# Normed input for the FFN panels from the third pair on, and split buffers at three distances

## What was changed

The raw input with its two shift columns moves to a tile `raw` of its own, rows 258 long, and is used by the first two pairs of panels of an FFN. During these pairs VectorE and ScalarE make the normed, modulated input in `u`, whose rows are now 256 long. From the third pair on the matmuls take `u`: 256 columns, no scaling behind them, silu straight from the bank, and one product of gate and up. The mixers keep using `u`. A tile of 32 elements now follows each split buffer, where one followed all three. The diff:

```diff
--- before.py
+++ after.py
@@ -60,13 +60,13 @@
 OUT_ORDER = (4, 6, 8, 10, 0, 2)
 HIDDEN_BLOCKS = 6
 PAIRS = FC // 2
+RAWS = 2
 PLACES = HIDDEN_BLOCKS // 2
 
 NEG = -1e30
 SLOT = 2048
 RAW_SLOTS = 4
 SPLIT_SLOTS = 3
-U_ROW = 384
 AHEAD = 2
 MERGE_BLOCKS = 2
 
@@ -455,14 +455,28 @@
         for i in range(1, PAIRS + 1):
             if (n, l, i) == ("1", 0, 2):
                 self.loads.append(("constants_second",))
-            if i < PAIRS:
+            if i < RAWS:
+                self.normed(n, l, at, 3 * i - 3)
+                self.pair("wg" + n, l, i)
+                self.normed(n, l, at, 3 * i)
+                self.pair("wu" + n, l, i)
+                self.normed(n, l, at, 3 * i + 3)
+            elif i < PAIRS:
                 self.pair("wg" + n, l, i)
                 self.pair("wu" + n, l, i)
             else:
                 self.ready(*(("mix", l, 3 * DC) if n == "1" else ("ffn1", l + 1, 0) if l + 1 < DEPTH else
                              ("final", DEPTH, 0)))
                 self.hold = True
-            self.run(self.accumulate("wd" + n, l, i - 1))
+            down = self.accumulate("wd" + n, l, i - 1)
+            next(down)
+            if i < RAWS:
+                self.normed(n, l, at, 3 * i + 6)
+            self.run(down)
+
+    def normed(self, n, l, at, first):
+
+        self.add("normed", "ffn" + n, l, at, range(first, min(first + 3, DC)), range(max(first - 3, 0), min(first, DC)))
 
     def accumulate(self, name, l, i):
         self.use((name, l, i))
@@ -671,8 +685,11 @@
         self.pairs = self.new_ring([both[1], both[0]])
         self.scores, self.turned = self.new_ring(banks[4:6]), self.new_ring(banks[6:8])
         self.raw = self.new_ring([self.tile(f"weights{i}", [P, SLOT]) for i in range(RAW_SLOTS)])
-        self.split = self.new_ring([self.tile(f"weights_split{i}", [P, 2, SLOT], F32R) for i in range(SPLIT_SLOTS)])
-        self.tile("space", [P, 32])
+        split = []
+        for i in range(SPLIT_SLOTS):
+            split.append(self.tile(f"weights_split{i}", [P, 2, SLOT], F32R))
+            self.tile(f"space{i}", [P, 32])
+        self.split = self.new_ring(split)
         self.const = {"both": self.tile("constants", [P, columns(CONST_SIZES["both"])[1]])}
         self.small = self.tile("small_parameters", [P, SMALL_N])
         self.h = self.tile("h", [P, DC, T])
@@ -1653,9 +1670,9 @@
     def second_tiles(self):
         sb = lambda name, shape, dtype=F32: self.tile(name, shape, dtype, self.stack)
         b = self.b = {}
-        u = sb("u", [P, DC, 2, U_ROW], F32R)
-        b["u_shift"], b["u"] = u[:, :, :, 0:T + 2], u[:, :, :, 0:T]
+        b["u"] = sb("u", [P, DC, 2, T], F32R)
         b["y"] = sb("y2", [P, HIDDEN_BLOCKS, 2, T], F32R)
+        b["raw"] = sb("raw", [P, DC, 2, T + 2], F32R)
         b["square_sum"] = sb("square_sum", [P, 1, T])
         b["factors"] = sb("factors", [P, T + 2])
         hidden = [sb(f"hidden{i}", [P, 2, T + 2]) for i in range(2)]
@@ -1894,9 +1911,12 @@
 
     def tensor_pair(self, key, j):
 
-        pe, u, (hi, lo, _, _) = self.pe, self.b["u_shift"], self.panel(key)
+        pe, u, (hi, lo, _, _) = self.pe, self.b["raw"], self.panel(key)
         name, l, i = key
         tag = ("ffn" + name[-1], l)
+        if i >= RAWS:
+            self.tensor_normed_pair(key, j)
+            return
         if j == 0:
             self.pairs.take(key)
             pe.wait_ge(*self.pairs.free(key))
@@ -1917,6 +1937,22 @@
         if j == 1 and not alternate:
             last.then_inc(*self.filled.inc(("bank", key, 0), ("read", key)))
 
+    def tensor_normed_pair(self, key, j):
+
+        pe, u, (hi, lo, _, _) = self.pe, self.b["u"], self.panel(key)
+        tag = ("ffn" + key[0][-1], key[1])
+        if j == 0:
+            self.pairs.take(key)
+            pe.wait_ge(*self.pairs.free(key))
+            pe.wait_ge(self.dve_wrote, ("weights", key))
+        order, cols = self.chunk_order(tag[0]), slice(j * P, (j + 1) * P)
+        for c in order:
+            pe.wait_ge(self.dve_wrote, ("u", tag, c))
+            last = self.parts(self.pairs.tile(key)[:, j, 0:T], (hi[:, c, cols], lo[:, c, cols]),
+                              (u[:, c, 0, :], u[:, c, 1, :]), c == order[0], c == order[-1])
+        if j == 1:
+            last.then_inc(*self.filled.inc(("bank", key, 0), ("read", key)))
+
     def tensor_accumulate(self, key, half):
 
         pe, (hi, lo, _, _) = self.pe, self.panel(key)
@@ -1956,11 +1992,13 @@
             elif what == "shifts":
                 name, l, shift = at
                 if before := self.tag_before(name, l):
-                    act.wait_ge(self.filled, ("read", ("wu" + before[0][-1], before[1], PAIRS - 1)))
+                    act.wait_ge(self.filled, ("read", ("wu" + before[0][-1], before[1], RAWS - 1)))
                 act.wait_ge(self.dve_wrote, ("coefficients", name, l))
-                self.scalar_hi(b["u_shift"][:, :, 0, T:T + 2], self.shifts(l, shift), ("shifts", (name, l)))
+                self.scalar_hi(b["raw"][:, :, 0, T:T + 2], self.shifts(l, shift), ("shifts", (name, l)))
             elif what == "raw":
                 self.scalar_raw(*at)
+            elif what == "normed":
+                self.scalar_normed(*at)
             elif what == "factors":
                 self.scalar_factors(*at)
             elif what == "first_gate":
@@ -2075,16 +2113,16 @@
 
     def scalar_raw(self, before, name, l, at):
 
-        act, b, u, order = self.act, self.b, self.b["u_shift"], self.chunk_order(name)
+        act, b, raw, order = self.act, self.b, self.b["raw"], self.chunk_order(name)
         if name == "ffn2":
             act.wait_ge(self.dve_wrote, ("y_r_out", l, RH - 1))
         for i, c in enumerate(order):
             if before:
                 act.wait_ge(self.dve_wrote, ("h2", before, c))
-            if read := self.u_read(name, l, c):
-                act.wait_ge(self.filled, read)
+            if earlier := self.tag_before(name, l):
+                act.wait_ge(self.filled, ("read", ("wu" + earlier[0][-1], earlier[1], RAWS - 1)))
             act.wait_ge(self.dve_wrote, ("coefficients", name, l))
-            act.do.activation(u[:, c, 0, 0:T], self.h[:, c, :], ACT.Copy, scale=b["coef"][:, 0, c:c + 1]).then_inc(
+            act.do.activation(raw[:, c, 0, 0:T], self.h[:, c, :], ACT.Copy, scale=b["coef"][:, 0, c:c + 1]).then_inc(
                 *self.act_wrote.inc(("hi", ("raw", (name, l), c))))
             act.do.activation(b["squares"][:, c, :], self.h[:, c, :], ACT.Square).then_inc(
                 *self.act_wrote.inc(("squares", (name, l), c)))
@@ -2102,7 +2140,8 @@
         act, bank = self.act, ("factors", (name, l), 0)
         act.wait_ge(self.filled, bank)
         if before := self.tag_before(name, l):
-            act.wait_ge(self.dve_wrote, ("up_scaled", before, PAIRS - 1))
+            act.wait_ge(self.dve_wrote, ("up_scaled", before, RAWS - 1))
+            act.wait_ge(self.dve_wrote, ("scaled_u", before, self.chunk_order(before[0])[-1]))
         act.do.copy(self.b["factors"][:, 0:T], self.scores.tile(bank)[:, 0:T]).then_inc(
             *self.act_wrote.inc(("factors", (name, l))))
         self.scores.emptied(bank, self.act_wrote, ("factors", (name, l)))
@@ -2110,8 +2149,16 @@
     def scalar_pair(self, key):
         act, (name, l, i) = self.act, key
         tag, at = ("ffn" + name[-1], l), 2 * (i % PLACES)
+        if name.startswith("wg"):
+            self.hidden.take((tag, i))
         buf = self.hidden.tile((tag, i))
-        if name.startswith("wg"):
+        if name.startswith("wg") and i >= RAWS:
+            act.wait_ge(self.filled, ("bank", key, 0))
+            act.wait_ge(*self.hidden.free((tag, i)))
+            act.do.activation(buf[:, :, 0:T], self.pairs.tile(key)[:, :, 0:T], ACT.Silu).then_inc(
+                *self.act_wrote.inc(("bank", key, 0)))
+            self.pairs.emptied(key, self.act_wrote, ("bank", key, 0))
+        elif name.startswith("wg"):
             act.wait_ge(self.dve_wrote, ("gate_scaled", tag, i))
             for j in range(2):
                 act.do.activation(buf[:, j, 0:T], buf[:, j, 0:T], ACT.Silu, bias=buf[:, j, T:T + 1]).then_inc(
@@ -2121,6 +2168,17 @@
                 act.wait_ge(self.filled, read)
             act.wait_ge(self.dve_wrote, ("up", tag, i))
             self.scalar_hi(self.b["y"][:, at:at + 2, 0, :], buf[:, :, 0:T], ("hidden", tag, i))
+
+    def scalar_normed(self, name, l, at, scale, low):
+
+        act, b, order = self.act, self.b, self.chunk_order(name)
+        for c in order[scale.start:scale.stop]:
+            if read := self.u_read(name, l, c):
+                act.wait_ge(self.filled, read)
+            act.wait_ge(self.dve_wrote, ("scaled_u", (name, l), c))
+            act.do.activation(b["u"][:, c, 0, :], b["squares"][:, c, :], ACT.Identity,
+                              bias=self.mods[:, 72 * l + at + c:72 * l + at + c + 1]).then_inc(
```

(44 more changed lines are left out.)

## The program it belongs to

```python
def modulate(h, shift, scale):
    return h * (1.0 + scale) + shift

def swiglu(u, wg, wu, wd):
    return (jax.nn.silu(u @ wg) * (u @ wu)) @ wd

for l in range(DEPTH):
    u = modulate(rmsnorm(h, norm_ffn1[l]), mod[:, :, 0], mod[:, :, 1])
    h = h + 0.5 * (1.0 + mod[:, :, 2]) * swiglu(u, ffn1_wg[l], ffn1_wu[l], ffn1_wd[l])
    ...          # norm, three mixers, output projection into h
    u = modulate(rmsnorm(h, norm_ffn2[l]), mod[:, :, 6], mod[:, :, 7])
    h = h + 0.5 * (1.0 + mod[:, :, 8]) * swiglu(u, ffn2_wg[l], ffn2_wu[l], ffn2_wd[l])
```

## The kernel as it stood

| | before |
|---|---|
| time, median of 3 | 1976.25 us |
| profiled execution | 1979.45 us, span 1978.1 us |
| TensorE matmul busy | 1879.3 us (95%) |
| VectorE busy | 1352.3 us (68%) |
| ScalarE busy | 955.4 us (48%) |
| chain that ended last | PE 67%, DVE 21%, ACT 10% |
| mean granted TensorE clock | 0.972 |

### Its profile

One profiled execution on the slowest core, in us unless ns is written; L12 is line 12 of the kernel. 1 busy time (PEld: TensorE's weight loads), 2 busy tenths in 40 slices (PEclk: granted clock), 3 DMA queues, 4 the chain that ended last, 5 costly groups with the idle time before them and its releaser, 6 DMA issues.

```text
span 1978.1 us, 34269 instructions
## 1 busy us (share of the span) xinstructions
PE 1879.3 (95%) x15080; PEld 1811.9 (92%) x15080; DVE 1352.3 (68%) x1831; ACT 955.4 (48%) x1320; POOL 62.3 (3%) x76
## 2 busy tenths in 40 slices
PE   7998988899999888999999999999999999999998
PEld 7987988899788887999989899999999999799998
DVE  5666676665766767777676857777777776856555
ACT  5564554455645545444455335345434456344443
POOL 0000100000001000000000000001000000010000
PEclk9998999989989998999999999999999999999999
DMA  7453446463443554566545344665666456345551
GB/s 305 173 198 130 185 184 226 184 240 144 186 179 139 222 212 179 226 246 243 218 184 236 117 168 181 248 253 236 235 239 248 193 195 237 125 149 192 177 186 65
DMA packets 59285, 389.71 MB, mean 197 GB/s; under 512 B 6656, under 2 KB 9472, under 8 KB 15232
## 3 DMA queue, kind: packets, MB, share of 16 engines
q1 hardware_dynamic: 59136, 387.52, 51.1%
HBM read 386.45 MB, written 1.05 MB: 196 GB/s over the span
## 4 chain that ended last, share of the span: by engine, by line
PE 67%; DVE 21%; ACT 10%; issue 1%; DMA 0%; POOL 0%; SPq 0%; DVEq 0%; ACTq 0%
PE banks L757 17%; PE banks L758 16%; PE banks L759 16%; DVE weights_split L905 7%; ACT weights_split L899 4%; PE bank L758 4%; PE bank L757 4%; PE bank L759 4%; ACT map L1340 2%; DVE weights L885 1%; DVE xbc L2311 1%; DVE map_stat L1528 1%; ACT map L1346 1%; PE bank L825 1%; PE bank L838 1%
## 5 line engine op out<-in xcount | busy, mean ns | idle before, releaser
L905 DVE TENSOR_TENSOR weights_split<-weights,weights_split 128x2048 fp32r<-128x2048 f32 (+2 forms) x306 | 657.1, 2149 | 320.1 <-ACT weights_split L899 319.4
L757 PE MATMUL banks<-u,weights_split 128*128 128x258 f32 (+2 forms) x2032 | 583.3, 287 | 20.2 <-DVE weights_split L905 11.4
L899 ACT CAST weights_split<-weights 128x2048 fp32r<-128x2048 f32 (+2 forms) x306 | 542.9, 1776 | 77.0 <-PE bank L759 45.2
L758 PE MATMUL banks<-u,weights_split 128*128 128x258 f32 (+2 forms) x2032 | 577.8, 284 | 0.0
L759 PE MATMUL banks<-u,weights_split 128*128 128x258 f32 (+2 forms) x2032 | 577.7, 284 | 0.0
L757 PEld LDWEIGHTS banks<-u,weights_split 128*128 128x128 f32 (+1 forms) x2032 | 389.3, 192 | 24.7 <-DVE weights_split L905 12.4
L758 PEld LDWEIGHTS banks<-u,weights_split 128*128 128x128 f32 (+1 forms) x2032 | 389.2, 192 | 0.4
L759 PEld LDWEIGHTS banks<-u,weights_split 128*128 128x128 f32 (+1 forms) x2032 | 388.7, 191 | 0.4
L757 PE MATMUL banks<-x,weights_split 128*128 128x256 f32 x1056 | 302.4, 286 | 15.0 <-DVE weights_split L905 10.0
L758 PE MATMUL banks<-x,weights_split 128*128 128x256 f32 x1056 | 296.7, 281 | 0.0
L759 PE MATMUL banks<-x,weights_split 128*128 128x256 f32 x1056 | 296.6, 281 | 0.0
(11 more groups left out here) (320 smaller groups left out, 2519.6 us busy)
## 6 DMA issues: line engine op xcount, KB each, us to landing
weights<-in_weights SPq DMA_DIRECT2D x262, 1024.0 KB, 6.9
weights<-in_ada SPq DMA_DIRECT2D x80, 1024.0 KB, 4.8
weights<-in_weights SPq DMA_DIRECT2D x36, 512.0 KB, 5.4
weights<-in_weights SPq DMA_DIRECT2D x4, 576.0 KB, 5.3
constants_second<-in_constants_second SPq DMA_DIRECT2D x1, 1792.0 KB, 9.3
weights<-in_weights SPq DMA_DIRECT2D x2, 640.0 KB, 7.4
h<-in_x SPq DMA_DIRECT2D x2, 512.0 KB, 5.2
out<-xbc SPq DMA_DIRECT2D x4, 256.0 KB, 2.1
```

The lines of the kernel that those rows point to most:

```text
L757: pe.matmul(out, left[0], right[0], start=start, stop=False, **more)
L758: pe.matmul(out, left[0], right[1], start=False, stop=False, **more)
L899: act.do.copy(split[:, 0, 0:n], raw[:, 0:n]).then_inc(*self.act_wrote.inc(("weights", key)))
L905: dve.do.tensor_tensor(split[:, 1, 0:n], raw[:, 0:n], split[:, 0, 0:n].bitcast(F32), ALU.subtract).then_inc(*self.dve_wrote.inc(("weights" ...
```

## On the chip

The kernel now needs 0.9% more time.

The kernel with the change took 1995.05 us (median of 4 runs, 1993.79 to 1997.91) against 1977.67 us before: a ratio of 1.009, with an interval of 1.0072 to 1.0107. It is slower by some 17 us. The profiled execution took 1995.66 us, with a span of 1994.4 us.

The account below looks back on a forecast made before the run. The prediction took TensorE, at its matmul pace, to bound the feed-forward stages. Gains of 25 us there and up to 7 us in the mixers, less stalls and 3 us for raw rows, netted about 26 us: 1950 us, range 1934 to 1972.

Parts of the forecast that it names:

- The gain: Feed-forward panel matmuls from the third pair on: 3,456 matmuls at 7.3 ns less each, 25 us won.
- The stall: First two pairs of each FFN: about 9 us of norm work added to VectorE, taken as 1 us of stall per FFN.
- The padded row and the mixers: Padded row costs time as the two columns do; 1,536 mixer row-panel matmuls gain up to 4.4 ns each, 7 us.
- rows of 258: First two pairs of panels: the new raw tile's rows, no longer padded, may cost 3 us.
- The terms of the sum: Whole kernel: 25 us from FFN matmuls and 7 us from mixers, less stalls and 3 us for raw rows; net about 26 us.
- The way to a slower kernel: Split buffers' two new distances slow panel matmuls from 113 to 118 ns: 39 us lost, about 1989 us; slower, chance 0.09.

## Looking back

### Why the prediction was wrong

It said 1950 us, and the kernel took 1995.05. The gain was sized well; the cost was sized at a tenth.

**The main cause.** The norm work that the change puts into the first two pairs of panels of each FFN makes TensorE wait and lose its clock. With the norm work left out, its tile read as the mixers leave it and the rest kept, the kernel took 1953.34 us, against 1980.17 for the kernel before beside it. The distances between matmul starts in the four FFNs give a balance: TensorE's waits and its time at half clock together held 8.6 us before, 51.4 us after, and 6.5 us without the norm work. The change therefore pays 43 us for a gain of 26.

**The gain: right.** The prediction took 7.3 ns off each of 3,456 matmuls, 25 us. The distances of the starts gave back 25.7 us. The kernel before with only the columns cut from 258 to 256, the shift left out, took 1951.46 us, a gain of 28.7 us against its own runs of before (1980.17 us), which shows where it comes from.

**The stall: the step that failed.** The prediction counted about 9 us of added VectorE work per FFN, saw an idle share of nearly a quarter, and took 1 us of stall per FFN. The work was less, 6.9 us (64 instructions, 27.4 us in all), and the stall was 10.7 us: 8.1 of waits and 2.6 of half clock. The idle share was read from 820 to 840 us, which lies behind the first two pairs; during these two (785 to 818 us) VectorE was busy for 23.59 of 33.00 us, so its idle share was no smaller there. Idle share was the wrong measure. A norm step passes from VectorE to ScalarE and back, and the split of the next panel uses ScalarE and then VectorE; in the trace both work off their queues in order. So a weight copy on ScalarE stands behind a norm step that waits for VectorE, which is busy with an earlier panel's result. In the first FFN a pair of copies that started at 816.73 us before started at 820.16 us after, right behind a norm step that had waited 2.36 us, though that FFN began 3.8 us earlier (its first raw chunk at 781.44 us against 785.26). The Trainium skill says the same of the queues (TensorE: Matmul & The Clock Gate, "Architectural detail: the array is 16× 32×32, not 1× 128×128"): ScalarE and VectorE are strict first-in, first-out. The trace agrees: the copy began right after the norm step ahead of it, which had waited 2.36 us.

Two parts of this can be told apart. With the normed tile made but read by no pair, the waits in the FFNs are 22.9 us: the delayed splits alone hold 18.7 us more than before, and TensorE's whole-run wait for splits is 40.7 us, where it was 21.4 before. The further 13.6 us up to the 36.5 of the change come when the third pair reads the tile before its last chunks are there: that line of waits held 24.0 us in all, and it vanished, partly into waits for splits, when the third pair took the raw input too (1980.19 us). With the last norm steps moved ahead of the second up panel the kernel took 1971.51 us, so the order of the same work decides over 23 us. Cutting the work finer did not help: with the third pair raw, four norm steps left waits of 22.5 us; nine steps over three pairs, the tile read from the fifth pair on, left 29.9 us (1990.21 us). That more handovers cost more is not shown by this, as the place of the steps moved as well.

**The clock: not foreseen.** Idle time cost more than its length. In the third pair of the first FFN, TensorE idled 3.94 and 2.37 us, and the granted clock was 0.50 (1.2 GHz) from 820 to 830 us, where it had been 1.00 (2.4 GHz) before. The windows after:

```profile
820.00:830.00 10.00, 7.47 (x33) 7.17 (x34) 7.39 (x9) 3.85 (x3) 0.00 (x0) 0.50 0.93 351
830.00:840.00 10.00, 10.00 (x90) 10.00 (x90) 5.20 (x6) 4.84 (x4) 0.00 (x0) 1.00 0.15 64
```

The Trainium skill (TensorE: Matmul & The Clock Gate, "What's actually happening") has the throttled state as the default, which activity releases. The trace agrees, for the level came back to 1.00 after TensorE had worked without a pause again. A denser stream of matmuls is not what lowers it: without norm work the same pace ran at 1.00.

**The padded row and the mixers: wrong, and small.** The prediction held both the two columns and the padded row to cost time, and gave the mixers up to 7 us. The padded row costs nothing that the runs show: with padded rows and 256 columns the mean distance was 113.3 ns. The 117.8 ns that was read as its price in the mixers is a pace that packed rows show as well (last section). The two mixer stretches, from the last matmul of a layer's first FFN to the first of its second, took 420.0 us with the rows packed, against 418.5 before. Nor did rows of 258 cost the first two pairs 3 us: the mean distance there was 119.9 ns, against 120.6. The terms of the sum, 25 and 7 less 4 and 3, make 25 us and not the 26 that it states, which changes nothing.

**The way to a slower kernel: right side, wrong reason.** It was given a chance of 0.09, through the distances of the split buffers. Put back to one distance, the kernel took 2005.08 us, not less.

### What to carry to other kernels

A gain on the bound engine is paid from the queues of the others: before adding work to an engine that is idle for a quarter of the time, look at which result the bound engine will need next, what stands ahead of it in each in-order queue, and where the new work passes between the queues that make it. Where the bound engine is TensorE, price a wait at more than its length, as the clock can fall with it (10.5 us on top of 32.3 here). And try the part that gains by itself: here two columns less were worth 1.5%, with none of the rest, though the kernel that showed it left the shift out, and a use of it has to put the shift elsewhere.

### What the runs showed of the hardware that was not expected

- Two columns of 258 cost 7.5 ns of 120.8, 6% for 0.8% of the columns (120.8 ns at 258 columns, 113.3 at 256 from the same padded rows). The Trainium skill gives the isolated distance as N / 2.4 + 2.5 ns (TensorE: Matmul & The Clock Gate, "Back-to-back issue gap"), 0.8 ns for two columns as an estimate. The measurement decides, for this stream of fp32r matmuls with a weight load before each.
- Width isn't all: 256 columns read from rows 258 long, which start 8 bytes further at each row, stood 118.7 ns apart on the mean, and the same 256 columns from packed or from 384-long rows 113.6 and 113.3. That the rows' starts cause this is not shown, as packed rows too can go slower, as follows.
- The same 256-column matmuls go at one of two paces at full clock. With the change and the split buffers at one distance, the packed tile went at 117.8 ns in every pair from the third on of the first FFN, and at 113.3 ns from the fourth pair on in the other three. The windows of that kernel, in the first FFN and in the second:

```profile
850.00:860.00 10.00, 10.00 (x87) 10.00 (x87) 5.79 (x8) 4.83 (x4) 0.00 (x0) 1.00 0.44 163
1260.00:1270.00 10.00, 10.00 (x91) 10.00 (x90) 6.55 (x6) 4.45 (x4) 0.00 (x0) 1.00 0.45 168
```

- The down product, the same matmuls on the same tile, stood 117.3 to 117.6 ns apart where its neighbours read the raw rows of 258 in all pairs, and 113.4 to 114.6 in the other kernels. In a mixer of the kernel with the change the distance went from 117.8 to 113.3 ns near 1037 us with nothing changed in the matmuls themselves. The pace seems to carry over from what ran before; no run here isolates it.
